# Eight-phase depthwise convolution with loaded tap matrices, and attention from products of weights and memory, in a two-layer decoder trunk on eight cores

## The chip, the cores and the metric

The kernel runs on all 8 cores of one Trainium2 chip, two of the sixteen sequences on each core, with no exchange between cores. The metric is the device time in microseconds of the slowest core, one launch for the whole trunk.

## The reference

Cut to the two stages that the change touches; `x` is (16, 2048, 1024), there are 2 layers, 4 heads of 256 and 256 memory tokens.

```python
for l in range(DEPTH):
    h = rms_norm(x, mix_norm_g[l])
    proj = h @ w_in[l]
    a, gl, u_pool, g_conv, g_pool = jnp.split(proj, split_at, axis=-1)
    yc = a * jax.nn.sigmoid(gl)                         # GLU, (B,S,512)
    yc = causal_dwconv(yc, conv_dw_w[l]) + conv_dw_b[l]  # 31 taps
    yc = jax.nn.silu(layer_norm(yc, conv_ln_g[l], conv_ln_b[l]))
    yc = yc @ w_conv_out[l]
    ...                                                 # pooling branch yp
    merged = jax.nn.sigmoid(g_conv) * yc + jax.nn.sigmoid(g_pool) * yp
    x = x + merged @ w_out[l]
    hq = rms_norm(x, xattn_norm_g[l])
    q = (hq @ w_q[l]).reshape(b, s, XA_HEADS, XA_HEAD_DIM)
    kv = mem_n @ w_kv[l]
    k, v = jnp.split(kv, 2, axis=-1)
    ...                                                 # k, v to heads
    sc = jnp.einsum("bshd,bmhd->bhsm", q, k).astype(jnp.float32) * xa_scale
    pr = jax.nn.softmax(sc, axis=-1).astype(v.dtype)
    att = jnp.einsum("bhsm,bmhd->bshd", pr, v).reshape(b, s, d)
    x = x + att @ w_o[l]
    ...                                                 # gated MLP with a 3-tap convolution
```

## The kernel before

A core works through eight passes `p`: each is one layer (`l = p % 2`) on one half of a sequence (1024 positions, `hf = (p // 2) % 2` says which), and has a mixer, an attention and an MLP stage; most matmuls are 128x128 weights against 512 positions of bf16. The weights come through a ring of 5 slots of 1 MB, loaded as f32 and cast by the DMAs of GpSimd's queue in the order of use; a slot is loaded again when its block has been read. For the depthwise convolution the DMAs of SyncE's queue move the gated input from 32 channels x 1024 positions to 32 channels x 4 phases x 256 columns, 16 groups of it; each group is 9 matmuls of 256 columns with tap matrices that VectorE builds from a mask and the taps. ScalarE evicts it three times (value, square, f32 copy), a layer norm and SiLU follow, and DMAs move the result back before the projection `mc` reads it, while TensorE computes the gates. The first half of a sequence computes K and V of the memory and keeps them in the tile `KV` for the second half. Queries, scores, weighted sums of V and the output projection then run in every pass.

Of the kernel before, what the change touches and what calls it, by code (L numbers as in the profile page):

```python
# [16 lines left out]
NSLOT = 5  # L17
EPS = 1e-6
NVL = 212
NV = 440  # L20
NG = 16
NTAP = 9
TWG = NTAP * 4

# [21 lines left out]
def consumption_order(hf):  # L46
    names = ["agl0", "agl1", "upb", "m0", "m1", "m2", "m3", "wo0", "wo1"]
    if hf == 0:
        names += ["kv0", "kv1", "kv2", "kv3"]
    names += ["wq0", "wq1", "woa0", "woa1"]  # L50
    for gi in range(3):
        names += ["g0_%d" % gi, "v0_%d" % gi]
    names += ["g1_0", "v1_0"]
    names += ["d0_%d" % p for p in range(4)]
    for gi in (1, 2):
        names += ["g1_%d" % gi, "v1_%d" % gi]
    names += ["d1_%d" % p for p in range(4)]
    return names
# [6 lines left out]
def prep_layer_stream(inp, l):  # L65
# [35 lines left out]
def phase_cols(v):  # L101
    return np.repeat(v.reshape(NG, 32), 4, axis=1).T

def prep_vecs(inp):
    v = np.zeros((128, NV), np.float32)
    for l in range(2):
        b = l * NVL
        v[:, b + 0:b + 8] = inp["mix_norm_g"][l].reshape(8, 128).T
        v[:, b + 8:b + 24] = phase_cols(inp["conv_dw_b"][l])
        v[:, b + 24:b + 40] = phase_cols(inp["conv_ln_g"][l])  # L110
        v[:, b + 40:b + 56] = phase_cols(inp["conv_ln_b"][l])
        v[:, b + 56:b + 64] = inp["pool_scale"][l].reshape(8, 128).T
        v[:, b + 64:b + 72] = inp["xattn_norm_g"][l].reshape(8, 128).T
        v[:, b + 72:b + 80] = inp["ffn_norm_g"][l].reshape(8, 128).T
        v[:, b + 80:b + 212] = inp["ffn_dw_w"][l].reshape(3, 44, 128).transpose(2, 1, 0).reshape(128, 132)
# [16 lines left out]
def prep_masks():  # L132
    p = np.arange(128)
    out = np.empty((128, 256), np.float32)
    out[:, 0:128] = (p[:, None] // 4) == (p[None, :] // 4)
    out[:, 128:256] = ((p[:, None] % 4) == (p[None, :] % 4)) / 512.0
    return out
# [118 lines left out]
def build_nc():  # L256
# [6 lines left out]
    taps = nc.dram_tensor("taps", [128, 2 * NG * TWG], F32, kind="ExternalInput").ap()  # L263
    masks = nc.dram_tensor("masks", [128, 256], F32, kind="ExternalInput").ap()
    yT = nc.dram_tensor("yT", [nseq, D, SEQ], F32, kind="ExternalOutput").ap()

    with contextlib.ExitStack() as es:
# [7 lines left out]
        KVt = sb("KV", 8192, BF16)  # L275
# [4 lines left out]
        TAPt = sb("TAP", 2 * NG * TWG, BF16)  # L280
        MASKt = sb("MASK", 256, BF16)
# [6 lines left out]
        CVH = sb("CVH", 2 * NG * 8, BF16)  # L288
# [10 lines left out]
        MASK = MASKt[:, 0:128]  # L299
        ONESP = MASKt[:, 128:256]  # L300
# [11 lines left out]
        CV = [arena(8192 + g * 528, 264, BF16) for g in range(NG)]  # L312
        CVA = arena(8192, NG * 264, BF16)
        YS = [arena(8192 + g * 512, 256, BF16) for g in range(NG)]
        YCB = [arena(16640 + g * 1024, 256, F32) for g in range(NG)]
# [23 lines left out]
        def tap_tile(p, g):  # L339
            return TW0[g] if g < 3 else TW[(13 * p + g - 3) % 3]  # L340

# [11 lines left out]
        tap_full = signals.dma("tap_full")  # L353
# [6 lines left out]
        mem_full = [signals.dma("mem_full%d" % i) for i in range(2)]  # L360
        y_out = [[signals.dma("y_out%d_%d" % (s, c)) for c in range(8)] for s in range(2)]
# [17 lines left out]
        def pe_program(h):  # L379
# [145 lines left out]
            def mixer(p):  # L525
# [27 lines left out]
                def ln_sum(g):  # L553
# [3 lines left out]
                    mm = pe.matmul(PS[bank_of["lnsum", p]][:], ONESP, SQB[g % 4][:], g == 0, g == NG - 1)  # L557
                    if g == NG - 1:
# [27 lines left out]
                for u in range(4):  # L586
# [3 lines left out]
                    for g in ((0,), (1, 2), (3, 4), (5,))[u]:  # L590
                        conv_group(g)
                for q in range(5):
                    conv_group(6 + 2 * q)
                    conv_group(7 + 2 * q)
# [44 lines left out]
            def attn(p):  # L639
                l, hf = p % 2, (p // 2) % 2  # L640
                kb = l * 4096
                KT = [KVt[:, kb + c * 256:kb + (c + 1) * 256] for c in range(8)]
                VV = [KVt[:, kb + 2048 + m * 1024:kb + 2048 + (m + 1) * 1024] for m in range(2)]
                hname = lambda kc, s: ("h", p, ATTN, kc, s)
                k = 0
                if hf == 0:
                    for jb in range(2):
                        blk = use_block(p, "kv%d" % jb)
                        for cc in range(4):
                            c = jb * 4 + cc  # L650
                            out = opened_next(("kt", p, c), act_tiles)
                            for kc in range(8):
                                pe.wait_ge(dve_tiles, ("memn", 0 if p < 2 else 3, kc))
                                mm = pe.matmul(out[:, 0:256], blk[:, kc * 512 + cc * 128:kc * 512 + (cc + 1) * 128], MEMN[kc], kc == 0, kc == 7)
                            mm.then_inc(*pe_sums.up(("kt", p, c)))
                            if cc % 2:
                                k += 1
                                old_half_one(p, ATTN, k)
                        block_read(p, "kv%d" % jb)
                    for jb in range(2):  # L660
                        blk = use_block(p, "kv%d" % (2 + jb))
# [997 lines left out]
```

## Time and profile before

| | us |
|---|---|
| median of 3 runs | 3981.77 |
| lowest | 3968.17 |
| the profiled execution's own time | 3974.42 |
| its span (slowest core; the cores 3946.6 to 3972.9) | 3972.9 |
| TensorE matmul busy | 3792.8 (95%), 17818 recorded |
| VectorE busy | 2580.2 (65%) |
| ScalarE busy | 1924.1 (48%) |
| GpSimd busy | 184.8 (5%) |
| DMA moved, mean rate | 348.08 MB, 88 GB/s |
| granted TensorE clock, mean of a core | 0.990 to 0.994 |

The profiled execution is one run on the slowest of its cores. Busy times are unions of instruction times on one engine, so shares of different engines overlap. A matmul's record holds its way through the array as well, so its mean length is more than the pace at which matmuls follow one another; the pace is read from a long row of them.

### The profile page before, as it was taken

The page shows a single profiled execution, that of the slowest core. Times are in us where ns is not written, and L with a number is a line of the kernel's source. Part 1 is how long each engine was busy: PE and PEld are TensorE (multiplying, and loading weights), DVE is VectorE, ACT ScalarE, POOL GpSimd, SP SyncE. Part 2 cuts the span into 40 slices and gives each one's busy share as a digit, 9 for nine tenths or more (in the row PEclk, how much of TensorE's full clock was granted, in tenths as well). Part 3 has the DMA queues.
Part 4 walks back from the last instruction along what each step waited for, and adds up shares of the span by engine and source line. Part 5 has one row for each costly group of instructions (what it writes and reads, how often), then busy time and mean ns, then how long its engine had stood idle before and what let it go on. Part 6 is the DMA issues. An engine that isn't in the chain of part 4 may idle for free.

```text
span 3972.9 us, 54543 instructions; the slowest of 8 cores (3946.6 to 3972.9 us)
## 1 busy us (share of the span) xinstructions
PE 3792.8 (95%) x17818; PEld 1779.1 (45%) x18176; DVE 2580.2 (65%) x3384; ACT 1924.1 (48%) x3811; POOL 184.8 (5%) x379
## 2 busy tenths in 40 slices
PE   6999999999899999999989999999999999999998
PEld 2444444444444445444444444544444444454443
DVE  3648765487555876559665487564876559655677
ACT  3545444454444544446444464444644455453544
POOL 1000010000000000000010000100000000000000
PEclk9999999999999999999999999999999999999999
DMA  7653353434852336333574524535257423362343
GB/s 136 128 85 67 70 97 74 85 70 77 169 117 48 65 67 118 63 61 62 110 147 100 99 52 85 99 66 92 54 110 156 106 51 75 64 116 55 59 77 72
DMA packets 108802, 348.08 MB, mean 88 GB/s; under 512 B 11888, under 2 KB 46960, under 8 KB 83952
## 3 DMA queue, kind: packets, MB, share of 16 engines
q0 software_dynamic: 41760, 275.11, 39.1%
q1 hardware_dynamic: 66768, 69.46, 6.1%
q8 instruction: 155, 2.54, 0.3%
q14 instruction: 119, 0.97, 0.1%
HBM read 586.05 MB, written 16.78 MB: 152 GB/s over the span
## 4 chain that ended last, share of the span: by engine, by line
PE 69%; DVE 16%; issue 7%; DMA 4%; ACT 3%; SPq 1%; DVEq 0%; another core or an unknown queue 0%; ACTq 0%; POOL 0%; POOLq 0%
PE ps L199 69%; DVE F L215 7%; DVE GB L215 3%; DMA AR<-AR 2%; DVE X L205 2%; DVE F L210 2%; DMA RING<-wst 1%; DVE H L215 1%; DVE SQ L205 1%; ACT RS L202 1%; DVE F L205 1%; DVE AR L205 1%; ACT AR L202 1%; SPq L224 1%; ACT F L202 0%
## 5 line engine op out<-in xcount | busy, mean ns | idle before, releaser
L199 PE MATMUL ps<-H,RING 128*128 128x512 bf16 x10052 | 2241.6, 380 | 51.8 <-DMA RING<-wst 22.1
L199 PEld LDWEIGHTS ps<-H,RING 128*128 128x128 bf16 x10240 | 1001.7, 98 | 1252.1 <-issue 67.0
L199 PE MATMUL ps<-AR,RING 128*128 128x512 bf16 x4755 | 1072.1, 382 | 35.6 <-DVE F L205 29.4
L202 ACT ACTIVATE AR<-ps 128x512 bf16<-128x512 f32 (+1 forms) x1040 | 587.5, 598 | 619.3 <-PE ps L199 615.6
L215 DVE SCALAR_TENSOR_TENSOR F<-AR,VEC,F 128x1024 f32<-128x1024 bf16 (+1 forms) x576 | 687.7, 1194 | 108.3 <-ACT F L202 67.6
L199 PEld LDWEIGHTS ps<-AR,RING 128*128 128x128 bf16 x4864 | 478.1, 99 | 616.1 <-issue 54.2
L205 DVE TENSOR_TENSOR X<-ps,X 128x512 f32<-128x512 f32 x512 | 341.4, 685 | 282.0 <-PE ps L199 279.7
L202 ACT ACTIVATE SQ<-X 128x512 bf16<-128x512 f32 x384 | 240.5, 629 | 567.4 <-DVE X L205 565.3
L202 ACT ACTIVATE GB<-F 128x1024 bf16<-128x1024 f32 (+1 forms) x224 | 206.9, 937 | 339.4 <-DVE F L215 339.2
L224 POOL DMA_DIRECT2D RING<-wst x280 | 148.2, 531 | 3473.5 <-PE ps L199 3390.0
L202 ACT ACTIVATE GB<-ps 128x512 bf16<-128x512 f32 x240 | 139.1, 599 | 322.5 <-PE ps L199 315.3
L215 DVE SCALAR_TENSOR_TENSOR H<-X,VEC,RS 128x512 bf16<-128x512 f32 x320 | 221.1, 745 | 111.0 <-ACT RS L202 111.0
L205 DVE TENSOR_TENSOR AR<-ps,F 128x512 bf16<-128x512 f32 x128 | 81.8, 686 | 298.7 <-ACT F L202 279.4
L215 DVE SCALAR_TENSOR_TENSOR GB<-AR,VEC,F 128x1024 bf16<-128x1024 bf16 x192 | 229.4, 1195 | 20.1
L202 ACT ACTIVATE F<-ps,VEC 128x512 f32<-128x512 f32 x352 | 241.7, 687 | 0.0
L205 DVE TENSOR_TENSOR SQ<-SQ 128x512 bf16<-128x512 bf16 x336 | 140.1, 417 | 30.4 <-ACT SQ L202 26.2
L205 DVE TENSOR_TENSOR F<-ps,GB 128x512 f32<-128x512 f32 x96 | 65.8, 685 | 133.7 <-PE ps L199 133.3
L199 PE MATMUL ps<-AR,WX 128*128 128x512 bf16 x622 | 144.2, 379 | 3.1 <-DMA AR<-AR 2.4
L205 DVE TENSOR_TENSOR AR<-GB 128x1024 bf16<-128x1024 bf16 x192 | 124.3, 647 | 20.4 <-ACT F L202 0.5
L210 DVE TENSOR_SCALAR F<-AR,VEC 128x1024 f32<-128x1024 bf16 x192 | 134.8, 702 | 0.0
L202 ACT ACTIVATE SQ<-ps,VEC 128x256 bf16<-128x256 f32 x256 | 107.6, 474 | 40.4 <-PE ps L199 37.1
L199 PE MATMUL ps<-AR,KV 128*128 128x512 bf16 x505 | 122.5, 379 | 0.9
(79 smaller groups left out, 1883.3 us busy)
## 6 DMA issues: line engine op xcount, KB each, us to landing
RING<-wst POOLq DMA_DIRECT2D x184, 1024.0 KB, 10.1
RING<-wst POOLq DMA_DIRECT2D x64, 704.0 KB, 8.2
RING<-wst POOLq DMA_DIRECT2D x32, 768.0 KB, 6.6
AR<-AR SPq DMA_DIRECT2D x256, 64.0 KB, 4.2
X<-xT SPq DMA_DIRECT2D x64, 256.0 KB, 12.6
yT<-X SPq DMA_DIRECT2D x64, 256.0 KB, 16.2
AR<-xT SPq DMA_DIRECT2D x40, 256.0 KB, 8.9
WX<-wst POOLq DMA_DIRECT2D x8, 1280.0 KB, 17.8
```

The source lines that it names most:

```text
L199: return Counted() if self.h is None else self.h.matmul(out, lhsT=lhsT, rhs=rhs, start=start, stop=stop)
L202: return Counted() if self.h is None else self.h.activation(out=out, in_=in_, func=func, **kw)
L205: return Counted() if self.h is None else self.h.tensor_tensor(out=out, in0=in0, in1=in1, op=op)
L210: return self.h.tensor_scalar(out=out, in0=in0, scalar1=scalar1, scalar2=None, op0=op0)
L215: return self.h.scalar_tensor_tensor(out=out, in0=in0, scalar=scalar, in1=in1, op0=op0, op1=op1)
L224: return Counted() if self.h is None else self.h.dma_start(out=out, in_=in_)
```

## The change

The convolution takes 8 phases of 16 channels: 32 groups of 128 columns with 5 tap matrices each, worked in pairs that share a bank. The tap matrices are no longer built by VectorE; they are loaded whole, one DMA for each pair on GpSimd's queue, into six buffers. VectorE evicts a pair (with its bias) to f32, and ScalarE makes value and square of that. The moves to phases and back are 32 DMAs each and pass instead of 16.

In attention the query projection and the output projection are folded into products with the memory: `aq` = w_q K^T (a 1024 x 256 matrix for each head) and `vo` = V w_o (256 x 1024 for each head). They are computed in the pass of the first half and stored to device memory (bf16, `aq_kept`, `vo_kept`). In the pass of the second half they come through the ring in place of the four blocks of w_q and w_o. Scores are then `aq` against the normalised input, 8 matmuls for a tile, and the output is `vo` against the normalised probabilities. The ring has a sixth slot; the tiles `KV` and `TAP` are gone.

```diff
 T = 1024
 ST = 512
 MEM = 256
-NSLOT = 5
+NSLOT = 6
 EPS = 1e-6
...
 def consumption_order(hf):
     names = ["agl0", "agl1", "upb", "m0", "m1", "m2", "m3", "wo0", "wo1"]
     if hf == 0:
-        names += ["kv0", "kv1", "kv2", "kv3"]
-    names += ["wq0", "wq1", "woa0", "woa1"]
+        names += ["kv0", "kv1", "wq0", "wq1", "kv2", "kv3", "woa0", "woa1"]
+    else:
+        names += ["aq0", "aq1", "vo0", "vo1"]
     for gi in range(3):
         names += ["g0_%d" % gi, "v0_%d" % gi]
...
-        put("wq%d" % j, kblock(inp["w_q"][l], r(512 * j, 512 * (j + 1))))
-        put("woa%d" % j, kblock(inp["w_o"][l], r(512 * j, 512 * (j + 1))))
+        put("wq%d" % j, kblock(inp["w_q"][l].T[512 * j:512 * (j + 1)], r(1024)))
+        put("woa%d" % j, kblock(inp["w_o"][l][512 * j:512 * (j + 1)], r(1024)))
...
 def prep_taps(inp):
-    out = np.zeros((2, NG, 32, 4, NTAP, 4), np.float32)
+
+
+    out = np.zeros((2, NG, NC, NPH, NTAP, NC, NPH), np.float32)
+    ch = np.arange(NC)
     for l in range(2):
-        w = inp["conv_dw_w"][l].reshape(31, NG, 32)
-        for j in range(4):
+        w = inp["conv_dw_w"][l].reshape(31, NG, NC)
+        for j in range(NPH):
             for m in range(NTAP):
-                for jo in range(4):
-                    lag = 4 * m + jo - j
+                for jo in range(NPH):
+                    lag = NPH * m + jo - j
                     if 0 <= lag <= 30:
-                        out[l, :, :, j, m, jo] = w[30 - lag]
-    return np.ascontiguousarray(out.transpose(2, 3, 0, 1, 4, 5).reshape(128, 2 * NG * TWG))
+                        out[l, :, ch, j, m, ch, jo] = w[30 - lag].T
+    return np.ascontiguousarray(out.reshape(2, NPAIR, 2, 128, NTAP * 128).transpose(0, 1, 3, 2, 4).reshape(2, NPAIR, 128, 2 * NTAP * 128))
 
 def prep_masks():
     p = np.arange(128)
-    out = np.empty((128, 256), np.float32)
-    out[:, 0:128] = (p[:, None] // 4) == (p[None, :] // 4)
-    out[:, 128:256] = ((p[:, None] % 4) == (p[None, :] % 4)) / 512.0
...
+    aq_kept = nc.dram_tensor("aq_kept", [2, 128, 8192], BF16, kind="Internal").ap()
+    vo_kept = nc.dram_tensor("vo_kept", [2, 128, 8192], BF16, kind="Internal").ap()
...
-        TW0 = [GBt[:, 4 * T + i * 128 * NTAP:4 * T + (i + 1) * 128 * NTAP] for i in range(3)]
-        TW = [arena(41216, 128 * NTAP, BF16)]
-        TW += [F[i][:, 0:64 * NTAP].bitcast(BF16) for i in range(2)]
-        Q = [arena(c * 2048, T, BF16) for c in range(8)]
-        ATT = [arena(16384 + c * 2048, T, BF16) for c in range(8)]
-        EB = [arena(32768 + i * 1024, ST, BF16) for i in range(4)]
+
+        TW = [GBt[:, 4 * T + i * 256 * NTAP:4 * T + (i + 1) * 256 * NTAP] for i in range(3)]
+        TW += [arena(41216, 256 * NTAP, BF16)]
+        TW += [F[i][:, 0:128 * NTAP].bitcast(BF16) for i in range(2)]
+        GATE10 = arena(41216, T, BF16)
+        AQA = arena(0, 8192, BF16)
+        VOA = AQA
+        PR = [arena(16384 + c * 2048, T, BF16) for c in range(8)]
+        KT = [arena(32768 + c * 512, MEM, BF16) for c in range(8)]
+        VT = [arena(36864 + c * 512, MEM, BF16) for c in range(8)]
...
-                    if g == NG - 1:
+                    both = SQB[g % 4][:].rearrange("p (t e n) -> p t e n", t=2, e=2)
+                    for e in range(2):
+                        mm = pe.matmul(PS[bank_of["lnsum", p]][:, 0:2 * NB], ONESP[:], both[:, :, e, :], g == 0 and e == 0, g == NPAIR - 1 and e == 1)
...
-                def conv_group(g):
-                    out = opened_next(("cv", p, g), act_tiles)
-                    tw = tap_tile(p, g)
-                    pe.wait_ge(dve_tiles, ("tap", p, g))
+                def conv_pair(g):
+                    out = opened_next(("cv", p, g), dve_tiles)
+                    tw = TW[g % NTW]
+                    pe.wait_ge(tap_full[g % NTW], (p, g))
                     pe.wait_ge(pool_tiles, ("halo", p))
-                    pe.wait_ge(cv_full[g], p)
-                    for m in range(NTAP):
-                        mm = pe.matmul(out[:, 0:256], tw[:, m * 128:(m + 1) * 128], CV[g][:, 8 - m:264 - m], m == 0, m == NTAP - 1)
+                    for e in range(2):
+                        cv = CV[2 * g + e]
+                        pe.wait_ge(cv_full[2 * g + e], p)
+                        for m in range(NTAP):
+                            col = (e * NTAP + m) * 128
+                            mm = pe.matmul(out[:, e * NB:(e + 1) * NB], tw[:, col:col + 128], cv[:, NHALO - m:NHALO - m + NB], m == 0, m == NTAP - 1)
...
-                            for r in range(4):
-                                pe.wait_ge(ac_full[4 * kc + r], p)
-                            rhs = A_[kc].rearrange("p (j n) -> p j n", j=4)[:, :, s * 128:(s + 1) * 128]
+                            for r in range(8):
+                                pe.wait_ge(ac_full[8 * kc + r], p)
+                            rhs = A_[kc].rearrange("p (j n) -> p j n", j=NPH)[:, :, s * NB // 2:(s + 1) * NB // 2]
...
+                kvb, wqb, wob = {}, {}, {}
+
+                def projected(kind, c, ready):
+
+                    name = "kv%d" % ((2 if kind == "vt" else 0) + c // 4)
+                    if c % 4 == 0:
+                        kvb[kind] = use_block(p, name)
+                    out = opened_next((kind, p, c), act_tiles)
+                    for kc in range(8):
+                        pe.wait_ge(dve_tiles, ("memn", 0 if p < 2 else 3, kc))
+                        col = kc * 512 + (c % 4) * 128
+                        mm = pe.matmul(out[:, 0:256], kvb[kind][:, col:col + 128], MEMN[kc], kc == 0, kc == 7)
+                    mm.then_inc(*pe_sums.up((kind, p, c)))
+                    if c % 4 == 3:
+                        block_read(p, name)
...
+                def query_product(hd):
+                    if hd % 2 == 0:
+                        wqb[0] = use_block(p, "wq%d" % (hd // 2))
+                    for i in range(4):
+                        out = opened_next(("aq", p, hd, i), act_tiles if i % 2 == 0 else dve_tiles)
+                        pe.wait_ge(act_tiles, ("kt", p, 2 * hd + 1))
+                        for e in range(2):
+                            for ec in range(2):
+                                col = ((hd % 2) * 2 + ec) * 1024 + (2 * i + e) * 128
+                                mm = pe.matmul(out[:, e * 256:(e + 1) * 256], wqb[0][:, col:col + 128], KT[2 * hd + ec], ec == 0, ec == 1)
+                        mm.then_inc(*pe_sums.up(("aq", p, hd, i)))
+                    if hd % 2 == 1:
+                        block_read(p, "wq%d" % (hd // 2))
+
+                def value_product(hd):
+                    if hd % 2 == 0:
+                        wob[0] = use_block(p, "woa%d" % (hd // 2))
+                    for mc in range(2):
+                        for oh in range(2):
+                            key = ("vo", p, hd, mc, oh)
+                            out = opened_next(key, act_tiles if oh == 0 else dve_tiles)
+                            pe.wait_ge(act_tiles, ("vt", p, 2 * hd + 1))
+                            for dc in range(2):
+                                col = ((hd % 2) * 2 + dc) * 1024 + oh * 512
+                                mm = pe.matmul(out[:], VT[2 * hd + dc][:, mc * 128:(mc + 1) * 128], wob[0][:, col:col + 512], dc == 0, dc == 1)
+                            mm.then_inc(*pe_sums.up(key))
+                    if hd % 2 == 1:
+                        block_read(p, "woa%d" % (hd // 2))
 
                 def scores(hd, s):
                     for mc in range(2):
                         out = opened_next(("sc", p, hd, s, mc), act_tiles)
                         if hf == 0:
-                            pe.wait_ge(act_tiles, ("kt", p, 2 * hd + 1))
-                        for dc in range(2):
-                            pe.wait_ge(act_tiles, ("q", p, 2 * hd + dc, s))
-                            mm = pe.matmul(out[:], KT[2 * hd + dc][:, mc * 128:(mc + 1) * 128], half(Q[2 * hd + dc], s), dc == 0, dc == 1)
+                            pe.wait_ge(act_tiles, ("aq", p, hd, 2))
+                            pe.wait_ge(dve_tiles, ("aq", p, hd, 3))
+                            aq, first = AQA, hd * 2048
+                        else:
+                            aq, first = use_block(p, "aq%d" % (hd // 2)), (hd % 2) * 2048
+                        for kc in range(8):
+                            pe.wait_ge(dve_tiles, hname(kc, s))
+                            col = first + kc * 256 + mc * 128
+                            mm = pe.matmul(out[:], aq[:, col:col + 128], half(H[kc], s), kc == 0, kc == 7)
                         mm.then_inc(*pe_sums.up(("sc", p, hd, s, mc)))
-
-                def heads(hd, s):
-                    e = [EB[2 * ((4 * s + hd) % 2) + mc] for mc in range(2)]
+                    if hf == 1 and s == 1 and hd % 2 == 1:
+                        block_read(p, "aq%d" % (hd // 2))
+
+                def denominator(hd, s):
                     out = opened_next(("den", p, hd, s), act_tiles)
                     for mc in range(2):
                         pe.wait_ge(act_tiles, ("sc", p, hd, s, mc))
-                        mm = pe.matmul(out[:], ONES1[:], e[mc], mc == 0, mc == 1)
+                        mm = pe.matmul(out[:], ONES1[:], half(PR[2 * hd + mc], s), mc == 0, mc == 1)
                     mm.then_inc(*pe_sums.up(("den", p, hd, s)))
-                    for dc in range(2):
-                        out = opened_next(("att", p, 2 * hd + dc, s), dve_tiles)
-                        for mc in range(2):
-                            mm = pe.matmul(out[:], VV[mc][:, hd * 256 + dc * 128:hd * 256 + (dc + 1) * 128], e[mc], mc == 0, mc == 1)
-                        mm.then_inc(*pe_sums.up(("att", p, 2 * hd + dc, s)))
-
-                for c in range(8):
-                    query(c, 0)
-                    if hf == 1:
-                        old_half_one(p, ATTN, c + 1)
-                for hd in range(3):
-                    scores(hd, 0)
-                    if hd == 0:
-                        side_by_side([(("q", p, c, 1), act_tiles, wq[0], 512, c * 128) for c in range(4)], H, 1, hname)
-                        block_read(p, "wq0")
-                    else:
-                        query(2 * hd + 2, 1)
-                        query(2 * hd + 3, 1)
-                    heads(hd, 0)
-                block_read(p, "wq1")
-                scores(3, 0)
-                scores(0, 1)
-                heads(3, 0)
-                heads(0, 1)
-                wa = [use_block(p, "woa0"), use_block(p, "woa1")]
-                open_sums(p, ATTN)
-                aname = lambda kc, s: ("att", p, kc, s)
 
                 def out_chunk(oc, s):
-                    chunk_half(("res", p, ATTN, oc, s), dve_tiles, wa[oc // 4], 512, (oc % 4) * 128, ATT, s, aname)
+                    out = opened_next(("res", p, ATTN, oc, s), dve_tiles)
+                    for kk in range(8):
+                        if hf == 0:
+                            pe.wait_ge(act_tiles, ("vo", p, kk // 2, 1, 0))
+                            pe.wait_ge(dve_tiles, ("vo", p, kk // 2, 1, 1))
+                            lhs = VOA[:, kk * 1024 + oc * 128:kk * 1024 + (oc + 1) * 128]
+                        else:
+                            blk = use_block(p, "vo%d" % (kk // 4))
+                            lhs = blk[:, (kk % 4) * 1024 + oc * 128:(kk % 4) * 1024 + (oc + 1) * 128]
+                        pe.wait_ge(dve_tiles, ("pr", p, kk, s))
+                        mm = pe.matmul(out[:], lhs, half(PR[kk], s), kk == 0, kk == 7)
+                    mm.then_inc(*pe_sums.up(("res", p, ATTN, oc, s)))
...
+                if hf == 0:
+                    for c in range(8):
+                        projected("kt", c, None)
+                        if c % 2:
+                            old_half_one(p, ATTN, (c + 1) // 2)
+                    query_product(0)
+                    query_product(1)
+                    scores(0, 0)
+                    query_product(2)
+                    scores(1, 0)
+                    denominator(0, 0)
+                    query_product(3)
+                    scores(2, 0)
+                    denominator(1, 0)
+                    scores(3, 0)
+                    denominator(2, 0)
+                    for c in range(4):
+                        projected("vt", c, None)
+                    scores(0, 1)
+                    denominator(3, 0)
+                    for c in range(4, 8):
+                        projected("vt", c, None)
+                    scores(1, 1)
+                    denominator(0, 1)
+                    value_product(0)
+                    scores(2, 1)
+                    denominator(1, 1)
+                    value_product(1)
+                    scores(3, 1)
+                    denominator(2, 1)
+                    value_product(2)
+                    denominator(3, 1)
+                    value_product(3)
+                    open_sums(p, ATTN)
+                    for oc in range(8):
+                        out_chunk(oc, 0)
+                else:
+                    scores(0, 0)
+                    old_half_one(p, ATTN, 1)
+                    old_half_one(p, ATTN, 2)
+                    scores(1, 0)
+                    denominator(0, 0)
+                    scores(2, 0)
+                    denominator(1, 0)
+                    scores(3, 0)
+                    denominator(2, 0)
+                    scores(0, 1)
+                    denominator(3, 0)
+                    scores(1, 1)
+                    denominator(0, 1)
+                    open_sums(p, ATTN)
+                    out_chunk(0, 0)
+                    out_chunk(1, 0)
+                    scores(2, 1)
+                    denominator(1, 1)
+                    out_chunk(2, 0)
+                    out_chunk(3, 0)
+                    scores(3, 1)
+                    denominator(2, 1)
+                    out_chunk(4, 0)
+                    out_chunk(5, 0)
+                    denominator(3, 1)
+                    out_chunk(6, 0)
+                    out_chunk(7, 0)
                 for oc in range(8):
                     out_chunk(oc, 1)
...
-                def conv_group(g):
-                    bias = vcol(LB + 8 + g)
-                    src = ps(("cv", p, g))[:, 0:256]
-                    act.wait_ge(pe_sums, ("cv", p, g))
+                def conv_pair(g):
+
+                    act.wait_ge(dve_tiles, ("cv", p, g))
                     if g >= 4:
                         act.wait_ge(pe_sums, ("lnsum", p, g - 4))
-                    act.activation(SQB[g % 4][:, 0:256], src, AF.Identity, bias=bias, scale=1.0)
-                    act.activation(SQB[g % 4][:, 256:512], src, AF.Square, bias=bias, scale=1.0).then_inc(*act_tiles.up(("ys", p, g)))
-                    if g >= 7:
-                        act.wait_ge(dve_tiles, ("zp", p, 2 if g < 11 else 3))
-                        if hf == 0:
-                            act.wait_ge(pool_tiles, ("uph", p, 2 if g < 11 else 3))
-                    act.activation(YCB[g], src, AF.Identity, bias=bias, scale=1.0).then_inc(*act_tiles.up(("cv", p, g)))
+                    act.activation(SQB[g % 4][:, 0:256], YCP[g], AF.Copy)
+                    act.activation(SQB[g % 4][:, 256:512], YCP[g], AF.Square).then_inc(*act_tiles.up(("ys", p, g)))
...
-                    for r in range(4):
-                        g = 4 * q + r
-                        act.activation(YS[g], YCB[g], AF.Silu, bias=vcol(LB + 40 + g), scale=vcol(LB + 24 + g)).then_inc(*act_tiles.up(("silu", p, g)))
+                    for r in range(8):
+                        g = 8 * q + r
+                        act.activation(YS[g], YCB[g], AF.Silu, bias=vcol(LB + 72 + g), scale=vcol(LB + 40 + g)).then_inc(*act_tiles.up(("silu", p, g)))
...
-                def tap_matrix(g):
-
-                    tw = tap_tile(p, g)
-                    out = tw.rearrange("p (m i j) -> p m i j", m=NTAP, j=4)
-                    m_ap = MASK.rearrange("p (i j) -> p i j", j=4).unsqueeze(1).to_broadcast([128, NTAP, 32, 4])
-                    tv = TAPt[:, (l * NG + g) * TWG:(l * NG + g + 1) * TWG]
-                    w_ap = tv.rearrange("p (m j) -> p m j", j=4).unsqueeze(2).to_broadcast([128, NTAP, 32, 4])
-                    dve.wait_ge(mask_full, "mask")
-                    dve.wait_ge(tap_full, "taps")
-                    if g >= 6:
-                        dve.wait_ge(pe_sums, ("cv", p, g - 3))
-                    dve.tensor_tensor(out, m_ap, w_ap, ALU.mult).then_inc(*dve_tiles.up(("tap", p, g)))
...
-                def behind_conv(g):
-                    if 3 <= g < NG - 3:
-                        tap_matrix(g + 3)
+                def conv_pair(g):
+
+                    src = ps(("cv", p, g))[:, 0:2 * NB].rearrange("p (e n) -> p e n", e=2)
+                    out = YCP[g].rearrange("p (e n) -> p e n", e=2)
+                    bias = VEC[:, LB + 8 + 2 * g:LB + 10 + 2 * g].unsqueeze(2).to_broadcast([128, 2, NB])
+                    dve.wait_ge(pe_sums, ("cv", p, g))
+                    if g >= 7:
+                        dve.wait_ge(dve_tiles, ("zp", p, 2 if g < 11 else 3))
+                        if hf == 0:
+                            dve.wait_ge(pool_tiles, ("uph", p, 2 if g < 11 else 3))
+                    dve.tensor_tensor(out, src, bias, ALU.add).then_inc(*dve_tiles.up(("cv", p, g)))
...
+                    if name[0:2] in ("aq", "vo"):
+                        q = int(name[2])
+                        saved, kept = (aq_saved, aq_kept) if name[0:2] == "aq" else (vo_saved, vo_kept)
+                        pool.wait_ge(saved[2 * q], p - 2)
+                        pool.wait_ge(saved[2 * q + 1], p - 2)
+                        pool.dma(RING[m % NSLOT], kept[p % 2, :, q * 4096:(q + 1) * 4096]).then_inc(*ring_full[m % NSLOT].up(m))
+                    else:
+                        off, n = BTAB[name]
+                        pool.dma(RING[m % NSLOT][:, 0:n], wst[p % 2, :, off:off + n]).then_inc(*ring_full[m % NSLOT].up(m))
...
+                def load_taps(g):
+
+                    if g >= NTW:
+                        pool.wait_ge(pe_sums, ("cv", p, g - NTW))
+                    pool.dma(TW[g % NTW], taps[l, g]).then_inc(*tap_full[g % NTW].up((p, g)))
...
+                for g in range(NTW):
+                    load_taps(g)
...
-                    for r in range(4):
-                        g = 4 * c + r
-                        sp.dma(CV[g][:, 8:264], GLU[c][32 * r:32 * r + 32, :]).then_inc(*cv_full[g].up(p))
+                    for r in range(8):
+                        g = 8 * c + r
+                        sp.dma(CV[g][:, NHALO:NHALO + NB], GLU[c][NC * r:NC * (r + 1), :]).then_inc(*cv_full[g].up(p))
...
-                    q, r = divmod(g, 4)
+                    q, r = divmod(g, 8)
                     sp.wait_ge(act_tiles, ("silu", p, g))
-                    sp.dma(A_[q][32 * r:32 * r + 32, :], YS[g]).then_inc(*ac_full[g].up(p))
+                    sp.dma(A_[q][NC * r:NC * (r + 1), :], YS[g]).then_inc(*ac_full[g].up(p))
...
+            def attn(p):
+
+                l, hf = p % 2, (p // 2) % 2
+                if hf == 0:
+                    for hd in range(4):
+                        sp.wait_ge(act_tiles, ("aq", p, hd, 2))
+                        sp.wait_ge(dve_tiles, ("aq", p, hd, 3))
+                        sp.dma(aq_kept[l, :, hd * 2048:(hd + 1) * 2048], AQA[:, hd * 2048:(hd + 1) * 2048]).then_inc(*aq_saved[hd].up(p))
+                    for hd in range(4):
+                        sp.wait_ge(act_tiles, ("vo", p, hd, 1, 0))
+                        sp.wait_ge(dve_tiles, ("vo", p, hd, 1, 1))
+                        sp.dma(vo_kept[l, :, hd * 2048:(hd + 1) * 2048], VOA[:, hd * 2048:(hd + 1) * 2048]).then_inc(*vo_saved[hd].up(p))
+
```

## Rows read from the trace of the kernel before

**Rows 1.** Timeline, mixer of the third pass: start, length, engine, operation, tiles, shape, count.

```profile
2073.09 1.08 PEld L199 LDWEIGHTS ps<-AR,F 128*128 128x128 bf16 x9
...
2073.30 1.15 PE L199 MATMUL ps<-AR,F 128*128 128x256 bf16 x9
...
2090.56 27.51 PEld L199 LDWEIGHTS ps<-H,RING 128*128 128x128 bf16 x128
```

**Rows 2.** Timeline of the moves back (SPq issues) and of TensorE behind them.

```profile
2098.17 11.52 SPq L224 DMA_DIRECT2D AR<-AR  x16
...
2118.41 0.81 PE L199 MATMUL ps<-AR,WX 128*128 128x512 bf16 x3
...
2120.01 1.67 PE L199 MATMUL ps<-AR,WX 128*128 128x512 bf16 x6 [0.79 <-DMA AR<-AR]
```

**Rows 3.** DMA queues of the page, and the convolution's first matmuls in the same mixer.

```profile
q0 software_dynamic: 41760, 275.11, 39.1%
...
2049.35 2.08 PE L199 MATMUL ps<-AR,GB 128*128 128x256 bf16 x9 [10.58 <-DMA AR<-AR]
```

More of the change, by code:

```diff
@@ L16 @@
 MEM = 256
-NSLOT = 5
+NSLOT = 6
 EPS = 1e-6
[L19 to L23, printed above, removed]
+NVL = 260
+NV = 536
+NPH = 8
+NC = 128 // NPH
+NG = 32
+NB = T // NPH
+NTAP = 5
+NHALO = NTAP - 1
+NPAIR = NG // 2
+NTW = 6
 def block_table():
@@ L995, in query, with projected @@
[L995 to L997 removed]
+                hf = (p // 2) % 2
+                def projected(kind, c):
+                    act.wait_ge(pe_sums, (kind, p, c))
+                    to = (KT if kind == "kt" else VT)[c]
+                    act.activation(to, ps((kind, p, c))[:, 0:256], AF.Copy).then_inc(*act_tiles.up((kind, p, c)))
@@ L1026, in attn @@
-                exponentials(0, 1)
-                denominators(3, 0)
-                denominators(0, 1)
-                for hd in range(1, 4):
-                    exponentials(hd, 1)
-                    square(p, ATTN, 2 * hd - 2, 0)
-                    square(p, ATTN, 2 * hd - 1, 0)
-                    denominators(hd, 1)
-                square(p, ATTN, 6, 0)
-                square(p, ATTN, 7, 0)
+                if hf == 0:
+                    for c in range(8):
+                        projected("kt", c)
+                        if c % 2:
+                            old_half_one(p, ATTN, (c + 1) // 2)
+                    query_product(0)
+                    query_product(1)
+                    exponentials(0, 0)
+                    query_product(2)
+                    exponentials(1, 0)
+                    denominator(0, 0)
+                    query_product(3)
+                    exponentials(2, 0)
+                    denominator(1, 0)
+                    exponentials(3, 0)
+                    denominator(2, 0)
+                    for c in range(4):
+                        projected("vt", c)
+                    exponentials(0, 1)
+                    denominator(3, 0)
+                    for c in range(4, 8):
+                        projected("vt", c)
+                    exponentials(1, 1)
+                    denominator(0, 1)
+                    value_product(0)
+                    exponentials(2, 1)
+                    denominator(1, 1)
+                    value_product(1)
+                    exponentials(3, 1)
+                    denominator(2, 1)
+                    value_product(2)
+                    denominator(3, 1)
+                    value_product(3)
+                    for oc in range(8):
+                        square(p, ATTN, oc, 0)
+                else:
+                    exponentials(0, 0)
+                    old_half_one(p, ATTN, 1)
+                    old_half_one(p, ATTN, 2)
+                    exponentials(1, 0)
+                    denominator(0, 0)
+                    exponentials(2, 0)
+                    denominator(1, 0)
+                    exponentials(3, 0)
+                    denominator(2, 0)
+                    exponentials(0, 1)
+                    denominator(3, 0)
+                    exponentials(1, 1)
+                    denominator(0, 1)
+                    square(p, ATTN, 0, 0)
+                    square(p, ATTN, 1, 0)
+                    exponentials(2, 1)
+                    denominator(1, 1)
+                    square(p, ATTN, 2, 0)
+                    square(p, ATTN, 3, 0)
+                    exponentials(3, 1)
+                    denominator(2, 1)
+                    square(p, ATTN, 4, 0)
+                    square(p, ATTN, 5, 0)
+                    denominator(3, 1)
+                    square(p, ATTN, 6, 0)
+                    square(p, ATTN, 7, 0)
@@ new lines, in value_product, with probabilities @@
+                def value_product(hd):
+                    for mc in range(2):
+                        key = ("vo", p, hd, mc, 1)
+                        dve.wait_ge(pe_sums, key)
+                        dve.wait_ge(aq_saved[hd], p)
+                        col = (2 * hd + mc) * 1024 + 512
+                        dve.copy(VOA[:, col:col + 512], ps(key)[:]).then_inc(*dve_tiles.up(key))
+                def probabilities(hd, s):
+                    dve.wait_ge(act_tiles, ("rd", p, hd, s))
+                    for mc in range(2):
+                        pr = half(PR[2 * hd + mc], s)
+                        dve.tensor_tensor(pr, pr, F[(4 * s + hd) % 4][:, 0:ST], ALU.mult).then_inc(*dve_tiles.up(("pr", p, 2 * hd + mc, s)))
@@ L1394, in ffn @@
                     old_half_one(p, FFN, k)
+                if (p // 2) % 2 == 0:
+                    for hd in range(4):
+                        dve.wait_ge(vo_saved[hd], p)
                 pairs(range(15))
```

303 lines of the change are left out of this document (128 added, 175 removed).

## The prediction

> TensorE bounds the kernel: it is busy 95% of the span, so what counts is the matmul time that goes and the new waits of TensorE.
>
> The weight loads of 128 matmuls of 512 columns take 27.51 us, 0.215 us each [rows 1]. In the second-half passes the query projection (128 matmuls) and the weighted sums (32) go, and scores grow from 32 to 128: 64 fewer, 13.8 us, in four passes 55 us. First-half passes trade 402 such matmuls for the same amount of columns.
>
> The convolution's matmuls halve in length. Nine of 256 columns take 1.15 us, about 0.11 us each, so 144 take 15.7 us [rows 1]. Now 160 of 128 columns follow. At half the length they take 9 us; but nine weight loads already fill 1.08 us [rows 1], and I can't read how fast loads can follow. I estimate 0.08 us each, 13 us, a gain of 3 us a pass, 22 in all (0 to 55).
>
> The price is in DMA. SyncE issued 16 moves back in 11.52 us, 0.72 us each, and TensorE, at 2118.4 done with its gates, already waited to 2120.0 [rows 2]. Thirty-two issues take 23 us: the last ends near 2121 instead of 2109.7, and with 4 us to land that is some 7 us of new waiting a pass, about 55 us. Tap matrices add 5.2 MB a pass to a queue that moves 275.11 MB in 39.1% of the span, 177 GB/s: 30 us of it, in a stage where the convolution already waited 10.58 us for its input [rows 3]. I take 15 us. The sixth slot and VectorE without tap building give back some 5 us, as TensorE waits for neither much.
>
> The sum is -55 - 22 + 55 + 15 - 5, about -12 us: no change within 2%, 3967 us.
>
> The strongest way to the other side: taps and moves starve the convolution at every pass, 15 us more each, which gives 4090 us.

## The result, and the profile after

The kernel became slower: the ratio of its time to the time of before is 1.026, 95% interval [1.022, 1.031]. Three of its runs took 4075.83, 4081.6 and 4081.73 us, with a median of 4081.6; the forecast was 3967 us. In some runs of every kernel here, the kernel before included, the four cores of one die show a lower granted clock than the others and take some per cent longer, so the times and the spans of cores below are those of dies without that. For the kernel before such cores took 3929.2 to 3982.5 us, with a median of 3955.8 (84 cores of 17 runs), and for the changed kernel 4048.2 to 4080.1, with a median of 4067.5 (28 cores).

| | before | after |
|---|---|---|
| span of the profiled core, us | 3972.9 | 4074.3 |
| granted TensorE clock of the cores | 0.990 to 0.994 | 0.972 to 0.978 |
| DMA moved, MB | 348.08 | 406.64 |
| packets | 108802 | 168570 |
| packets under 512 B | 11888 | 84192 |

TensorE's waits by what ended them, of the kernel before:

```profile
PE ps L199 <- DMA AR<-AR: 27.9, 8, 10.6
PE ps L199 <- ACT F L202: 14.6, 8, 2.1
```

and of the kernel after (total, times, longest, in us):

```profile
PE ps L205 <- DMA AR<-AR: 111.5, 19, 21.0
PE ps L205 <- DMA GB<-taps: 40.3, 12, 6.4
PE ps L205 <- ACT F L208: 30.6, 18, 2.1
...
PE ps L205 <- ACT SQ L208: 15.7, 19, 1.4
```

`AR<-AR` are the moves to phases and back. The waits for moves grew by 83.6 us, and those for the taps (40.3) and for ScalarE's squares (15.7) are new.

In the second pass the kernel before had no wait of TensorE for a move. Three rows of its timeline, the last gates, the first convolution matmuls and the first `mc` matmuls:

```profile
547.35 27.79 PE L199 MATMUL ps<-H,RING 128*128 128x512 bf16 x125
574.98 1.15 PE L199 MATMUL ps<-AR,GB 128*128 128x256 bf16 x9
...
642.55 2.32 PE L199 MATMUL ps<-AR,WX 128*128 128x512 bf16 x10
```

The same pass of the changed kernel:

```profile
569.85 27.79 PE L205 MATMUL ps<-H,RING 128*128 128x512 bf16 x128
602.58 0.69 PE L205 MATMUL ps<-AR,GB 128*128 128x128 bf16 x5 [4.94 <-DMA AR<-AR]
607.71 0.69 PE L205 MATMUL ps<-AR,GB 128*128 128x128 bf16 x5 [4.44 <-DMA AR<-AR]
608.20 5.72 PE L205 MATMUL ps<-H,RING 128*128 128x512 bf16 x16
...
625.96 0.72 PE L205 MATMUL ps<-AR,GB 128*128 128x128 bf16 x10
626.52 0.38 PE L205 MATMUL ps<-SQ,ONESP 128*128 128x256 bf16 x2
...
642.58 1.22 PE L205 MATMUL ps<-AR,GB 128*128 128x128 bf16 x10 [5.07 <-DMA GB<-taps]
...
684.91 0.81 PE L205 MATMUL ps<-AR,WX 128*128 128x512 bf16 x3
686.98 1.67 PE L205 MATMUL ps<-AR,WX 128*128 128x512 bf16 x7 [1.26 <-DMA AR<-AR]
```

Read four things there. Ten convolution matmuls of 128 columns start 0.56 us ahead of what follows them: 0.056 us each, about half of the 0.11 us that 256 columns took. TensorE stood still twice for the first two moves. Behind the waits 16 matmuls of 512 columns took 5.72 us instead of 3.62, and ten of 128 took 1.22 us instead of 0.72: the granted clock had fallen (0.50 from 602.2 to 612.4 us and from 639.7 to 650.0). And at `mc` (WX), where the forecast put most of the price, the wait is 1.26 us.

To place the loss, the span of the profiled core is cut at two marks in each pass: the moment TensorE comes to the first convolution matmul, and the one at which it comes to the first `mc` matmul (start less the wait ahead of it). The first stretch holds the convolution and most gates.

| us | before | after |
|---|---|---|
| convolution to `mc`, 8 passes | 573.5 | 715.3 |
| all the rest, up to the last matmul | 3389.2 | 3348.7 |

The convolution's stretch lost 141.8 us, the rest gained 40.5. The difference, 101.3 us, is that of the spans within 0.1 us. These are the slowest cores of the two profiled executions; over all eight cores of each the medians are 568.5 and 705.5 us for the convolution's stretch, and 3382.9 and 3342.4 for the rest.

### The profile page after: what moved, and what is told of

Its sections match the earlier page's. It is cut to its first block, busy times and chain, and to the rows that moved or that the text cites. A ratio compares the mean times of both kernels' runs of the same rounds, so it can differ in the third digit from the quotient of the medians.

```text
span 4074.3 us, 56465 instructions; the slowest of 8 cores (4052.4 to 4074.3 us)
## 1 busy us (share of the span) xinstructions
PE 3757.6 (92%) x18432; PEld 1765.3 (43%) x18432; DVE 2604.3 (64%) x3448; ACT 1867.7 (46%) x3763; POOL 256.4 (6%) x506
## 2 busy tenths in 40 slices
DMA packets 168570, 406.64 MB, mean 100 GB/s; under 512 B 84192, under 2 KB 86240, under 8 KB 143712
## 3 DMA queue, kind: packets, MB, share of 16 engines
q14 instruction: 124, 1.02, 0.1%
## 4 chain that ended last, share of the span: by engine, by line
PE 62%; DVE 16%; DMA 8%; issue 7%; ACT 6%; SPq 1%; DVEq 0%; POOL 0%; ACTq 0%; POOLq 0%
PE ps L205 62%; DVE F L221 6%; DMA AR<-AR 5%; DMA GB<-taps 3%; ACT AR L208 2%; DVE GB L221 2%; DVE X L211 2%; DVE AR L211 1%; DVE F L216 1%; DVE H L221 1%; ACT F L208 1%; DVE F L211 1%; DVE SQ L211 1%; SPq L230 1%; ACT L208 1%
## 5 line engine op out<-in xcount | busy, mean ns | idle before, releaser
L205 PE MATMUL ps<-H,RING 128*128 128x512 bf16 x9728 | 2168.3, 383 | 49.3 <-ACT F L208 30.6
L205 PEld LDWEIGHTS ps<-H,RING 128*128 128x128 bf16 x9728 | 955.9, 99 | 1214.9 <-issue 113.6
L205 PE MATMUL ps<-AR,RING 128*128 128x512 bf16 (+1 forms) x4608 | 998.0, 377 | 28.4 <-DVE F L211 28.4
L208 ACT ACTIVATE AR<-ps 128x512 bf16<-128x512 f32 (+2 forms) x1040 | 581.7, 587 | 583.6 <-PE ps L205 581.8
L205 PEld LDWEIGHTS ps<-AR,RING 128*128 128x128 bf16 x4608 | 454.1, 99 | 559.9 <-issue 53.7
L230 POOL DMA_DIRECT2D RING<-wst x264 | 139.4, 530 | 2999.8 <-PE ps L205 2994.1
L208 ACT ACTIVATE SQ<-AR 128x256 bf16<-128x256 f32 x256 | 91.1, 409 | 259.6 <-DVE AR L211 259.1
L211 DVE TENSOR_TENSOR AR<-AR,F 128x512 bf16<-128x512 bf16 x128 | 82.7, 688 | 193.3 <-ACT F L208 193.3
L205 PE MATMUL ps<-AR,GB 128*128 128x128 bf16 x720 | 63.9, 248 | 143.1 <-DMA AR<-AR 102.8
L211 DVE TENSOR_TENSOR AR<-ps,VEC 128x256 f32<-128x256 f32 x128 | 52.0, 420 | 184.4 <-PE ps L205 184.0
## 6 DMA issues: line engine op xcount, KB each, us to landing
yT<-X SPq DMA_DIRECT2D x64, 256.0 KB, 15.7
```

The source lines that it names most:

```text
L205: return Counted() if self.h is None else self.h.matmul(out, lhsT=lhsT, rhs=rhs, start=start, stop=stop)
L208: return Counted() if self.h is None else self.h.activation(out=out, in_=in_, func=func, **kw)
L211: return Counted() if self.h is None else self.h.tensor_tensor(out=out, in0=in0, in1=in1, op=op)
L230: return Counted() if self.h is None else self.h.dma_start(out=out, in_=in_)
```

## Why the moves came late: the queue in the two traces

GpSimd's issues in the second pass, before:

```profile
544.95 0.54 POOL L224 DMA_DIRECT2D WX<-wst  x1
```

and after:

```profile
580.10 1.59 POOL L230 DMA_DIRECT2D GB<-taps  x3 [12.34 <-DVE H L221]
581.65 0.56 POOL L230 DMA_DIRECT2D AR<-taps  x1
582.17 1.09 POOL L230 DMA_DIRECT2D F<-taps  x2
583.21 0.59 POOL L230 DMA_DIRECT2D WX<-wst  x1
```

Before, the 1280 KB of WX were asked for 21 us ahead of the first move to phases (565.9). After, GpSimd waits for the last half of the normalised input, asks for six tap loads of 320 KB, and only then for WX: 3.2 MB asked for in the 9 us ahead of the first move (588.79). The DMA queues (packets, MB, share of the engines' time) in the 15 us from the first move on, and the moves issued in them (KB each, median us to landing), before:

```profile
q0 software_dynamic: 111, 0.84, 33.5%
q1 hardware_dynamic: 1512, 0.69, 19.2%
...
AR<-AR SPq DMA_DIRECT2D x16, 64.0 KB, 2.2
```

and after:

```profile
q0 software_dynamic: 660, 2.63, 100.8%
q1 hardware_dynamic: 258, 0.06, 3.1%
...
AR<-AR SPq DMA_DIRECT2D x11, 32.0 KB, 16.1
```

Here q0 is GpSimd's queue and q1 is SyncE's. After the change GpSimd's queue kept the 16 engines busy, the moves got 3.1% of their time instead of 19.2%, and a move took 16.1 us (median) to land instead of 2.2. Two theories fit: C, the bytes of the tap loads ahead of the moves fill the DMA engines; S, twice as many moves of half the size, in packets of 256 B, are slow by themselves.

## The experiments

### Attention and the sixth slot alone

The kernel before, with all of the attention part and the ring slot of the change:

```diff
-NSLOT = 5
+NSLOT = 6
...
-        names += ["kv0", "kv1", "kv2", "kv3"]
-    names += ["wq0", "wq1", "woa0", "woa1"]
+        names += ["kv0", "kv1", "wq0", "wq1", "kv2", "kv3", "woa0", "woa1"]
+    else:
+        names += ["aq0", "aq1", "vo0", "vo1"]
...
```

> The kernel before with the new attention and the sixth ring slot alone; the convolution stays as it was. Both traces give the stretch from a pass's first mc matmul to the next pass's convolution, waits for the moves taken off: 407.8 us before and 393.5 after in a second-half pass, 426.5 and 430.3 in a first-half pass. If the loss is all in the convolution's stage, four passes of each kind give 4 x 14 - 4 x 4 = 40 us less: ratio 0.990, about 3932 us where before takes 3974. If attention (the products, their stores, the reloads) carries part of the loss, the ratio is 1.00 or above.

Two runs took 3922.06 and 3903.28 us. The spans of 32 cores are 3885.6 to 3922.0, median 3895.9. That is 60 us below the 3955.8 of before, and 50 below the 3946.0 of the 24 cores of the kernel before that were measured beside it on the same chip. The stretches between the marks are 574.4 us for the convolution, as before, and 3335.3 for the rest, 53.9 us less. Attention carries none of the loss; it gained somewhat more than expected, as the four first-half passes paid 4 us in all instead of 16. The four second-half passes gained 57 us.

### All tap loads thin

```diff
-                            mm = pe.matmul(out[:, e * NB:(e + 1) * NB], tw[:, col:col + 128], cv[:, NHALO - m:NHALO - m + NB], m == 0, m == NTAP - 1)
+                            mm = pe.matmul(out[:, e * NB:(e + 1) * NB], tw[:, 0:128], cv[:, NHALO - m:NHALO - m + NB], m == 0, m == NTAP - 1)
...
-                    pool.dma(TW[g % NTW], taps[l, g]).then_inc(*tap_full[g % NTW].up((p, g)))
+                    pool.dma(TW[g % NTW][:, 0:128], taps[l, g, :, 0:128]).then_inc(*tap_full[g % NTW].up((p, g)))
```

> The changed kernel, but the load of a pair's taps brings one matrix of the ten (128 of 1280 columns) and all ten matmuls of the pair use it, so the convolution's values are not the reference's; number of loads, moves and matmuls as in the changed kernel. Theory C (the bytes of the tap loads fill the DMA engines while the gated input is moved to phases): the waits of TensorE for the moves (111.5 us) and for the taps (40.3 us) fall below 40 us together, the granted clock goes back to 0.985 or more, and the time is about 3900 us, ratio 0.98. Theory S (twice as many moves of half the size are slow by themselves): only the 40 us for the taps go, the moves' wait stays near 100 us, time about 4030, ratio 1.015.

One run took 3952.41 us; 20 cores took 3912.3 to 3950.8, median 3931.8, against 4067.5 of the changed kernel. The waits:

```profile
PE ps L205 <- DMA AR<-AR: 49.4, 13, 12.0
PE ps L205 <- ACT F L208: 30.2, 18, 2.1
...
PE ps L205 <- ACT SQ L208: 21.0, 22, 2.3
...
PE ps L205 <- DMA GB<-taps: 6.4, 5, 2.5
```

The convolution's stretch is 595.3 us (715.3 changed, 573.5 before) and the clock of the cores 0.987 to 0.992. The bytes of the tap loads are worth 120 us in the stretch (129 in the median of the eight cores) and 136 us in the median core, more than the whole loss. Theory S, which left 100 us of waits for the moves, falls. In the 15 us from the first move of the second pass on the queues read:

```profile
q0 software_dynamic: 213, 1.81, 77.2%
q1 hardware_dynamic: 1095, 0.25, 8.9%
...
AR<-AR SPq DMA_DIRECT2D x18, 32.0 KB, 6.8
```

Both numbers of C missed a little: waits for moves and taps of 55.8 us where under 40 were expected, a time some 50 us above the 3900.

In the second pass TensorE's timeline reads:

```profile
555.00 27.79 PE L205 MATMUL ps<-H,RING 128*128 128x512 bf16 x128
582.63 0.72 PE L205 MATMUL ps<-AR,GB 128*128 128x128 bf16 x10
583.19 3.62 PE L205 MATMUL ps<-H,RING 128*128 128x512 bf16 x16
...
594.85 0.38 PE L205 MATMUL ps<-SQ,ONESP 128*128 128x256 bf16 x2 [2.26 <-ACT SQ L208]
```

At the convolution there is no wait for the moves and no lower clock; but there is a wait for the squares, which is new: ScalarE now squares what VectorE has evicted, and VectorE has the pooling steps between.

### The moves cut in two, on the kernel before

```diff
-                        sp.dma(CV[g][:, 8:264], GLU[c][32 * r:32 * r + 32, :]).then_inc(*cv_full[g].up(p))
+                        for h in range(2):
+                            src = GLU[c][32 * r:32 * r + 32, :].rearrange("p (j n) -> p j n", j=4)[:, :, h * 128:(h + 1) * 128]
+                            sp.dma(CV[g][:, 8 + h * 128:136 + h * 128], src).then_inc(*cv_full[g].up(p))
...
```

and the same for the moves back.

> The kernel before with each move to phases and each move back cut in two by columns: 32 and 32 moves a pass with packets of 256 B, as in the changed kernel, and nothing else. Theory S: the waits for the moves grow from 27.9 us towards 110 us, ratio 1.018 or more. Theory C: they grow by 20 us at most, ratio 1.000 to 1.005.

Runs of 4018.6, 3995.98 and 3995.11 us; 32 cores took 3968.6 to 4020.8, median 3988.9. That is 33 us or 0.8% above before, and 43 us or 1.1% above the 3946.0 of the kernel before on the same chip. The waits for moves in the profiled core:

```profile
PE ps L199 <- DMA AR<-AR: 36.1, 20, 4.2
```

That is 8 us more than before, but the sum hides two changes. At `mc`, behind the moves back, the waits rose from 2.4 to 33.7 us (25.3 to 33.7 on the eight cores, 0 to 2.4 before); in the second pass TensorE waits 1.17, 1.60 and 2.66 us there. At the convolution, behind the moves to phases, they fell from 25.5 to 2.4 us (2.4 to 9.8 on the eight cores, 14.5 to 27.5 before); why they fell was not looked into. So 32 small moves to phases do not starve the convolution by themselves. The small moves have a price, above the 0.5% that C allowed and below the 1.8% of S, and it lies at the moves back, where the forecast had put it.

### WX asked for behind the taps

```diff
-                off, n = BTAB["wx"]
-                pool.dma(WX[:], wst[l, :, off:off + n]).then_inc(*wx_full.up(p))
                 used(p, "upb")
...
                 for g in range(6, NPAIR - NTW):
                     load_taps(g + NTW)
+                off, n = BTAB["wx"]
+                pool.dma(WX[:], wst[l, :, off:off + n]).then_inc(*wx_full.up(p))
```

> The changed kernel with one load put elsewhere: WX (1.28 MB a pass), which stood right behind the first six tap loads and ahead of the moves to phases, is asked for behind the last tap load. Theory C: 1.28 MB at some 180 GB/s is 7 us less of queue ahead of the first move; the waits for the moves fall by some 50 us, with less time at the lower clock, time about 4020 us, ratio 1.012. Theory S: no change against the changed kernel, ratio 1.026.

Runs of 4004.67 and 4011.82 us; 20 cores took 3978.7 to 4010.2, median 3995.6, 72 us below the changed kernel. The waits:

```profile
PE ps L205 <- DMA AR<-AR: 53.0, 11, 13.2
PE ps L205 <- DMA GB<-taps: 40.4, 15, 5.2
```

The convolution's stretch is 652.6 us. No byte and no move was taken away: one load changed its place, and the waits for the moves halved, by 58.5 us where some 50 were expected. The runs are 8 to 15 us below the expected 4020.

### Only the first six tap loads thin

```diff
-                            col = (e * NTAP + m) * 128
+                            col = 0 if g < NTW else (e * NTAP + m) * 128
...
-                    pool.dma(TW[g % NTW], taps[l, g]).then_inc(*tap_full[g % NTW].up((p, g)))
+                    n = 128 if g < NTW else 2 * NTAP * 128
+                    pool.dma(TW[g % NTW][:, 0:n], taps[l, g, :, 0:n]).then_inc(*tap_full[g % NTW].up((p, g)))
```

> The changed kernel, but only the first six tap loads of a pass, those asked for ahead of the moves to phases, bring one matrix instead of ten, and the matmuls of these six pairs use that one matrix (the convolution's values are not the reference's); the other ten loads are whole. If what counts is the queue ahead of the moves, TensorE's wait for the moves falls from 111.5 us to some 50 as with all loads thin, the waits for the taps stay near 40 us, the eight stretches from the first convolution matmul to the first mc matmul sum to some 640 us (715 in the changed kernel, 595 with all loads thin), and the time is about 3990, ratio 1.005. If the sum of the tap bytes in the stage counts and not their place, a thing of 10 loads in 16 remains: moves' wait near 90 us, time about 4040, ratio 1.017.

The ratio to the kernel before, measured beside it, is 1.0074 [1.0036, 1.0113]; 44 cores took 3969.2 to 4008.1, median 3994.1. The waits:

```profile
PE ps L205 <- DMA AR<-AR: 53.0, 10, 13.6
PE ps L205 <- DMA GB<-taps: 49.2, 16, 7.2
```

The convolution's stretch is 652.8 us (640 expected). For the moves it is the place that counts: with the six loads ahead of the moves thin, the waits for the moves (53.0 us) are nearly as low as with all sixteen thin (49.4), while the waits for the taps stay. The other ten loads are not free, though. Of the 120 us that the tap bytes cost in the stretch, 62.5 go with the first six loads and 57.5 with the other ten, for which TensorE waits 49.2 us here. The two kernels that lightened the queue ahead of the moves, by other means, agree within 2 us in the median core.

## Why the prediction was wrong

The forecast was no change, 3967 us; the kernel became 2.6% slower, 4081 us.

**The main cause.** The loads of whole tap matrices, 5.2 MB a pass, fill the DMA engines just when the gated input is to be moved to phases. Six of them and WX, 3.2 MB, are asked for in the 9 us ahead of the first move. In the 15 us behind it, in the second pass, GpSimd's queue had all of the engines' time and the moves 3.1%, and a move took 16.1 us to land, where it had been 2.2. TensorE waited 111.5 us for moves (27.9 before) and 40.3 for taps, and then ran at a lower clock. With every tap load cut to a tenth of its bytes, and the number of loads, moves and matmuls kept, the stretch from convolution to `mc` went from 715.3 to 595.3 us (573.5 before) and the median core from 4067.5 to 3931.8 us (3955.8 before). About half of that lies in what stands ahead of the moves: with only WX put behind the tap loads the stretch was 652.6 us and the median core 3995.6, and with only the first six tap loads of a pass cut to a tenth 652.8 and 3994.1, at a ratio to before of 1.0074. The other half goes with the ten later tap loads, for which TensorE still waits in both (40.4 and 49.2 us).

**The step that failed: the price of the tap loads.** The prediction took 15 us for all passes, out of 5.2 MB at 177 GB/s, that is 30 us of the queue a pass, in a stage where the convolution already waited for its input. How it got from 30 us a pass to 15 us in all it did not work out. The loads cost 120 us in the convolution's stretch. The sum of bytes was right. What it left out is the order: a queue with 3.2 MB in it at some 180 GB/s is 18 us of DMA, and the moves asked for behind it had to be there in 9 us. The second pass shows it, without any wait for moves before and with 9.4 us after. It also left out that GpSimd, which now waits for the last half of the normalised input ahead of the tap loads, asks for WX late: under 6 us ahead of the first move instead of 21. The strongest way to the other side, that taps and moves starve the convolution at every pass by 15 us more each, 4090 us in all, named this mechanism. That its time came so close to 4081 is in part luck, as it stands on the same terms for the moves back and for the convolution's matmuls. The price of the former was some 50 us too high and the gain of the latter 32 us too low, and costs that it had left out, of the clock and of new waits for ScalarE, made up for most of that, as told below.

The Trainium skill, DMA: Bandwidth & Descriptors, section Queues, rings and completion order, says that a DMA engine takes turns between queues by whole packets. The trace fits that in kind: in those 15 us both queues were served, 660 packets of GpSimd's with 2.63 MB and 258 of SyncE's with 0.06 MB, some 4 KB against 256 B each, so beside a queue of large packets one of small packets got few bytes. Whether the two took strict turns these sums do not show.

**The clock was not in the sum.** Behind the waits 16 matmuls of 512 columns took 5.72 us instead of 3.62, and ten of 128 started 1.02 us ahead of what follows instead of 0.56. The granted clock was 0.50 for part of the first row and all of the second, that is the lower of the two levels, 1.2 GHz instead of 2.4, after TensorE had stood still for 4 to 5 us. The mean granted clock of the profiled core fell from 0.991 to 0.972. Matmuls were busy for 128 us at the lower level, against 42 before. As they take twice as long there, half of it is the price, an estimate of 64 us against 21. With all tap loads cut to a tenth it is 34 us, so most of it comes with the waits.

**The price of the moves back was put too high.** The forecast was 7 us a pass, 55 us. Thirty-two issues did take 23.2 us, as reckoned. But they began 22.7 us ahead of TensorE's coming to `mc`, where 20.2 was read from the kernel before, and the last landed in 2.0 to 4.1 us, in most passes about 2 and not 4; the waits at `mc` are 8.6 us in all, against 2.4. TensorE also came later by some 2 us a pass, held up by ScalarE's doubled number of SiLUs (waits 30.6 us, 14.6 before). With each move of the kernel before cut in two, and nothing else changed, the waits at `mc` were 33.7 us and the median core took 3988.9 us, 33 more (43 more than the kernel before on the same chip). So the mechanism is real where TensorE comes as early as before, and there it is 60 to 80% of what was forecast.

**The gain of the convolution was put too low.** 0.08 us a matmul and 22 us were forecast; the pace is 0.056 us, 160 take 9.0 us instead of 15.7 for 144 of twice the length, and the gain is 54 us. The Trainium skill, TensorE: Matmul & The Clock Gate, section Back-to-back issue gap, gives about 81 ns for 128 columns in a stream of weight loads and matmuls; this trace shows 56, and the measurement decides. The page's figure for an isolated matmul is its columns at 2.4 GHz plus 2.5 ns, 55.8 ns for 128; the trace shows that here with a weight load for each matmul.

**The gain of attention was about right.** 55 us were forecast for the four second-half passes and none for the others. With attention and the ring slot alone the four second-half passes took 57 us less, the four first-half passes 4 more, and the rest of the kernel in all 53.9 us less; the median core took 3895.9 us against 3955.8. Some 8 us of that are waits for weights (22.1 before, 14.0 then), for which the sixth slot may be the reason, though no run took it alone; the prediction had 5 us for the slot and for VectorE together. In the changed kernel 40.5 us of the gain are seen. The prediction's 402 matmuls of a first-half pass are 400 by the program, counted as 512 columns each, both before and after, and its 3967 is 12 below 3979, where the runs of before took 3968.17 to 3981.77; neither matters.

**A cost that was not in the sum.** VectorE now evicts the convolution and ScalarE squares the result, so the sums wait for two engines in a row, with pooling steps on VectorE between: 15.7 us of new waits, 21.0 with all tap loads cut to a tenth. With these, the SiLUs and the rest of the waits for moves, the convolution's stretch is in that kernel still 22 us longer than before (8 in the median of the eight cores), although its matmuls are 54 us shorter. That these parts add up so is read from the waits; no run took the eviction alone.

## What to carry to other kernels

A load has a size and a place: before adding one, list what stands in the DMA queues in the 20 us ahead of each short transfer that the critical engine needs, and divide by the rate. Putting one large load behind the small moves gave back 72 us here without removing a byte. A constant that an engine off the critical path builds on the spot is not improved by loading it, if its bytes meet a transfer on the path. And a wait of TensorE costs more than its length: here some 155 us of new waits came with an estimated 43 us of matmuls at the lower clock.

## What was not expected of the hardware

Matmuls of 128 columns, each with its own weight load, follow each other at 0.056 us, although one weight load is recorded as 0.098 us. In the second pass of the changed kernel ten such loads take 0.66 us together:

```profile
625.85 0.66 PEld L205 LDWEIGHTS ps<-AR,GB 128*128 128x128 bf16 x10
```

So the records of weight loads overlap one another, and the 0.12 us that a load took in a row of 256-column matmuls was about the matmuls' pace and not its own.

SyncE's issue of a move is mostly 0.55 to 0.60 us long, but single issues took up to 8.2 us, and up to 7.2 us in the kernel before. All 15 issues of over 3 us in the profiled core of the changed kernel are among the moves to phases, where GpSimd's loads fill the engines; in its second pass one took 6.2 us, and the 32 issues were spread over 31 us. The kernel before has three, in the three passes in which TensorE waited 4 to 11 us for the convolution's input.
